# One decoder layer with sparse attention and product-key experts: block 0 of four runs ahead of blocks 1 to 3

### Which function is being tuned?

```python
mod = silu(c) @ w_ada + b_ada
sh1, sc1, g1, sh2, sc2, g2 = split(mod, 6)
h = rmsnorm(x, norm1_g) * (1 + sc1) + sh1
hq, hfp, hi, hg, aq, ak, av, iq, ik, iw, ga, gb = split(h @ w_in)
ya = hgrn2_mix(hq, hfp, hi, hg, ...)          # gated linear recurrence
yb = dsa_mix(q, k, v, iq, ik, iw)             # indexer: relu(iq @ ik), best 128 keys a query, softmax with ALiBi
merged = sigmoid(ga) * (ya @ w_a) + sigmoid(gb) * (yb @ w_b)
x = x + g1 * (merged @ w_out)
h2 = rmsnorm(x, norm2_g) * (1 + sc2) + sh2
# experts: 8 heads, each picks 16 of 16,384 experts for every token by two top-16 lists of 128 keys
qry = (h2 @ wq).reshape(T, 8, 2, 128)
sc = einsum('thpd,hpnd->thpn', qry, subkeys)
eidx, gates = top16 of the 16 x 16 sums of the two top-16 lists, softmax of them
a = gelu(einsum('td,thkd->thk', h2, u[eidx]))
x = x + g2 * einsum('thk,thkd->td', gates * a, v[eidx])
```

### What was edited?

Block 0 gets its own path, with its own buffers. Its attention comes first; its gates, branch products, output product, norm, queries and scores follow at once, before the index projections and the attention of blocks 1 to 3. Its routing (`route0`), dot products (`dots_quarter`) and sums (`add_quarter`) are put in quarters of a head between the pieces of the attention, branch and output stages of the other three blocks, and GpSimd gathers its rows into a ring of 10 rows of its own. The sums of block 0 use stationary operands of 128 x 32: of 128 gathered rows each belongs to one group of 8 tokens, so a gather holds 16 experts of 8 tokens for `v` (the numbers are re-laid by a small matmul, `turn`, and the weights by another, `spread`). The stages of blocks 1 to 3 work on 384 tokens at once in place of 512; their weights come in tiles of 1 MB through two slots, from one packed array. The index mask moves from GpSimd to VectorE, the modulation terms 2 to 5 move ahead of the recurrence, and the transposes of the subkeys are replaced by keys that lie transposed in memory. After this the expert loop runs over three blocks.

```diff
+    RING0 = 10
+    NG = NB - 1
+    TG = NG * P
+    LATER = range(1, NB)
+    COLUMNS = [4 * (n % 4) + n // 4 for n in range(PK)]
...
+    FIRST_ROWS = [("u", 0, k) for k in range(PK)]
+    for head in range(1, PH):
+        for quarter in range(4):
+            FIRST_ROWS += [("u", head, 4 * quarter + k) for k in range(4)]
+            FIRST_ROWS += [("v", head - 1, 4 * quarter + k) for k in range(4)]
+    FIRST_ROWS += [("v", PH - 1, k) for k in range(PK)]
...
         @block.gpsimd
...
+            pool.wait_ge(filled, fills[("out0", 1)] + 1)
+            for head in range(PH):
+                pool.wait_ge(route0_done, head + 1)
+                for quarter in range(4):
+                    gather_u0(head, quarter)
+                    if head:
+                        gather_v0(head - 1, quarter)
+            for quarter in range(4):
+                gather_v0(PH - 1, quarter)
...
-            with pool.Fori(1, NB * PH // 2) as i:
+            with pool.Fori(1, NG * PH // 2) as i:
                 for u in range(2):
                     gather_head(2 * i + u, u)
...
         @block.tensor
...
+            def add_quarter(head, quarter):
+
+                fill_read(pe, ("spread", head))
+                ns = range(4 * quarter, 4 * quarter + 4)
+                number = [FIRST_ROWS.index(("v", head, n)) for n in ns]
+                for m in number:
+                    pe.wait_ge(row0_in[m % RING0], 16 * (m // RING0 + 1))
+                for h in range(2):
+                    for n, m in zip(ns, number):
+                        g, q = COLUMNS[n], slice(32 * (n % 4), 32 * (n % 4) + 32)
+                        last = nc.tensor.matmul(sums[q, h, :], spread[:, 32 * g:32 * g + 32],
+                                                row0(m)[:, 512 * h:512 * h + 512],
+                                                start=head == 0 and quarter == 0,
+                                                stop=head == PH - 1 and quarter == 3)
+                        if h == 1:
+                            last.then_inc(v0_used, 1)
...
+            for b in LATER:
+                for h in range(IH):
+                    s = slice((h % 2) * HD, (h % 2 + 1) * HD)
+                    if h == 0:
+                        fill_read(pe, ("idx_in", 4))
+                    done(product(("I", b, h), [(iqT[s, h // 2, b * P:(b + 1) * P], ikT[s, 0:(b + 1) * P])],
+                                 (b + 1) * P))
+                turn(2 * b)
+                for quarter, key in enumerate(BESIDE[b]):
+                    beside_one(key)
+                    add_quarter(2 * b - 2, quarter)
+                spread_weights(2 * b - 1)
+                heads(b)
+                spread_weights(2 * b)
...
             for j in range(16):
                 if j + 1 < 16:
                     query(j + 1)
                 fill_read(pe, ("qry", j))
                 ps = bank(("sc", j))
-                for b in range(NB):
+                for b in range(NG):
                     last = nc.tensor.matmul(ps[:, b * P:(b + 1) * P], qyT[:, j % 2, b * P:(b + 1) * P], skT[:, j, :],
                                             start=True, stop=True)
                 done(last)
...
         @block.vector
...
+            h2_block(0, x2_0, h2_0)
+            dve.wait_ge(h2_ready, 1)
+
+
+            fill_read(dve, ("sc0", 0))
+            route0(0)
+            route0(1)
+            for quarter in range(4):
+                dots_quarter(0, quarter)
+            weights0(0)
+            fill_read(dve, ("sc0", 3))
+            route0(2)
...
+                for r in range(TOPK // 8):
+                    src = I_t if r == 0 else wk
+                    step(V.max(selw[:, 0:8], src[:, 0:W]))
+                    step(V.match_replace(wk[:, 0:W], selw[:, 0:8], src[:, 0:W], TAKEN))
+                    if r % 4 == 3:
+                        dots_quarter(2 * b - 1, r // 4)
...
+                weights0(2 * b - 1)
+                if 2 * b + 1 < PH:
+                    route0(2 * b + 1)
+                heads(b)
...
+                weights0(2 * b)
+                if 2 * b + 2 < PH:
+                    route0(2 * b + 2)
+
+            for j in range(KD):
+                dve.wait_ge(gate_open, 1 + j // 2 + 1)
+                take(V.tensor_tensor(m1[:, j, :], m1[:, j, :], ready(("ya_wa", j))[:, 0:TG], ALU.mult))
+                if j % 2:
+                    dots_quarter(PH - 1, j // 2)
+            weights0(PH - 1)
```

More of the change, by code:

```diff
@@ L85, in hybrid_hgrn2_dsa_peer_kernel @@
         plan(("qT", b), "A")
+    for n in range(2, 6):
+        for h in range(2):
+            plan(("ada", n, h), "A")
     for b in range(NB):
@@ L241, in hybrid_hgrn2_dsa_peer_kernel, with row, row0 @@
         w_ring = [v3(WR, KD, D, 8192 * s) for s in range(NW)]
-        rows = v3(WR, RING, D)
+        w_small = [WR[:, 2048 * s:2048 * s + 2048] for s in range(2)]
+        def row(slot):
+            at = (slot + RING // 2) % RING * D
+            return WR[:, at:at + D]
+        def row0(number):
+            at = 6144 + number % RING0 * D
+            return WR[:, at:at + D]
         filled = sem("filled")
@@ L437, in _, with slot_empty @@
                                base=0, pattern=[[-1, P]], channel_multiplier=1).then_inc(d_masked, 1)
[L438 to L443, removed]
+            def slot_empty(number):
+                kind, head, k = FIRST_ROWS[number - RING0]
+                if kind == "u":
+                    pool.wait_ge(u0_used, PK * head + k + 1)
+                else:
+                    pool.wait_ge(v0_used, PK * head + k + 1)
@@ new lines, in gather_u0 @@
+            def gather_u0(head, quarter):
+                for k in range(4 * quarter, 4 * quarter + 4):
+                    number = FIRST_ROWS.index(("u", head, k))
+                    if number >= RING0:
+                        slot_empty(number)
+                    pool.indirect_dma_start(
+                        row0(number), None, peer_u[0],
+                        bass.IndirectOffsetOnAxis(ap=ei0[:, head * PK + k:head * PK + k + 1], axis=0))\
+                        .then_inc(row0_in[number % RING0], 16)
@@ new lines, in gather_v0 @@
+            def gather_v0(head, quarter):
+                now = idx_now[:, head % 2 * PK:head % 2 * PK + PK]
+                if quarter == 0:
+                    fill_read(pool, ("turn", head))
+                    pool.tensor_copy(now, ei_v[:, head * PK:(head + 1) * PK]).then_inc(idx0_set, 1)
+                    pool.wait_ge(idx0_set, head + 1)
+                for n in range(4 * quarter, 4 * quarter + 4):
+                    number, g = FIRST_ROWS.index(("v", head, n)), COLUMNS[n]
+                    slot_empty(number)
+                    pool.indirect_dma_start(
+                        row0(number), None, peer_v[0],
+                        bass.IndirectOffsetOnAxis(ap=now[:, g:g + 1], axis=0))\
+                        .then_inc(row0_in[number % RING0], 16)
@@ L584, in _ @@
                 take(("qT", b), qT[:, 4 * b:4 * b + 4, :], quads)
+            for n in range(2, 6):
+                take_ada(n)
             def root(b):
@@ L611, in _, with beside, exp_row @@
             root(NB - 1)
[L612 to L622, removed]
+            for b in range(NB):
+                take(("yaT", b), yaT[:, :, b * P:(b + 1) * P], quads)
+            def beside(b):
+                for key in BESIDE[b]:
+                    take(key, (m1 if key[0] == "ga" else m2)[:, key[1], :], lambda ps: ps[:, 0:TG])
+            def exp_row(b, h):
                 W = (b + 1) * P
+                n = AH * b + h
                 act.wait_ge(z_ready, n + 1)
@@ L649, in _ @@
                          lambda ps: ps[:, 0:W].rearrange("p (a b) -> p a b", a=W // P))
-                    n += 1
-                    if h:
-                        beside(b, h - 1)
-                beside(b, AH - 1)
-                if b == 0:
-                    act.wait_ge(ya_ready, 1)
-                    for b2 in range(NB):
-                        take(("yaT", b2), yaT[:, :, b2 * P:(b2 + 1) * P], quads)
-            take_ada(4)
-            take_ada(5)
+                    if b and h == 0:
+                        take_turn(2 * b + 1)
@@ new lines, in heads @@
+                    if b == 0 and h in FIRST_GATES:
+                        name, half = FIRST_GATES[h]
+                        cols = slice(512 * half, 512 * half + 512)
+                        take(FIRST_GATES[h], (m1_0 if name == "ga0" else m2_0)[:, cols], whole)
+            heads(0)
+            fill_read(act, ("gb0", 1))
+            nc.scalar.activation(XR[:, 0:2 * D], XR[:, 0:2 * D], ACT.Sigmoid).then_inc(gate_open, 1)
+            act.wait_ge(yb_ready, 1)
+            take(("ybT", 0), ybT0, quads)
@@ new lines, in _, with take_q0 @@
+            for h in range(2):
+                take(("mT", h), mT0[:, 4 * h:4 * h + 4, :], quads)
+            act.wait_ge(x_ready, 1)
```

(181 more changed lines are left out.)

774 lines of the change are left out of this document (476 added, 298 removed).

### Where does the old version spend its time?

The page is one execution under the profiler, slowest core; times in us unless marked ns, Lnnn a source line. Parts: engine busy times, 40 slices in busy tenths (PEclk is TensorE's granted clock), DMA queues, the critical chain, the costliest instruction groups (busy, mean ns, idle before and its releaser), DMA issues.

```text
span 2132.2 us, 19546 instructions
## 1 busy us (share of the span) xinstructions
PE 1650.8 (77%) x4256; PEld 774.1 (36%) x4256; DVE 1280.8 (60%) x2916; ACT 424.5 (20%) x990; POOL 1093.8 (51%) x1077
## 2 busy tenths in 40 slices
PE   5999899999999995777656776567775676856676
PEld 2544654544455542333222332223332232322232
DVE  5124568561325666767586767657677676777645
ACT  2122332222021221211112111112111211112110
POOL 0000000000002767777677777777777777777775
PEclk9999989789999998888877888788888787987888
DMA  9124422103222999999999999999999999999998
GB/s 348 50 79 158 158 80 92 66 0 119 109 79 83 332 345 364 386 388 388 402 321 369 395 388 383 380 361 340 391 389 383 378 407 339 385 380 382 346 395 317
DMA packets 172896, 610.56 MB, mean 286 GB/s; under 512 B 22449, under 2 KB 22577, under 8 KB 172849
## 3 DMA queue, kind: packets, MB, share of 16 engines
q0 software_dynamic: 147456, 536.94, 66.4%
q1 hardware_dynamic: 25394, 73.08, 9.1%
HBM read 607.85 MB, written 2.10 MB: 286 GB/s over the span
## 4 chain that ended last, share of the span: by engine, by line
PE 63%; issue 12%; DMA 9%; DVE 8%; POOL 4%; ACT 2%; SPq 0%; POOLq 0%; DVEq 0%; ACTq 0%
PE PS L939 35%; PE PS L747 22%; DMA WR<-in_peer_u,idx_now 8%; POOL WR L459 4%; DVE MODS L1298 3%; PE PS L903 3%; PE PS L753 1%; DVE VG L1157 1%; DVE selw L1156 1%; DMA XR<-in_x 1%; PE PS L927 1%; ACT SM L719 1%; DVE VG L1148 0%; DVE aw L1298 0%; PE PS L771 0%
## 5 line engine op out<-in xcount | busy, mean ns | idle before, releaser
L939 PE MATMUL PS<-WR,SM 128*128 128x512 f32 x2032 | 946.1, 629 | 419.5 <-ACT SM L719 410.8
L1298 DVE CUSTOM_DVE_ANT_0 MODS<-WR,HT 128x1024 f32<-128x1024 f32 x512 | 621.9, 1225 | 237.0 <-DMA WR<-in_peer_u,idx_now 223.7
L939 PEld LDWEIGHTS PS<-WR,SM 128*128 128x128 f32 x2032 | 408.9, 203 | 957.5 <-issue 512.4
L459 POOL DMA_INDIRECT WR<-in_peer_u,idx_now x512 | 543.2, 1061 | 195.3 <-issue 125.6
L459 POOL DMA_INDIRECT WR<-in_peer_v,idx_now x512 | 532.9, 1041 | 172.4 <-issue 144.7
L747 PE MATMUL PS<-HT,WR 128*128 128x512 f32 x464 | 207.3, 607 | 0.0
L712 ACT ACTIVATE aw<-aw 128x16 f32<-128x16 f32 x32 | 6.9, 216 | 991.6 <-DVE aw L1298 991.6
L719 ACT ACTIVATE SM<-ident,aw 128x128 f32<-128x128 f32 x512 | 153.6, 387 | 23.4 <-DVE aw L1304 15.7
L747 PEld LDWEIGHTS PS<-HT,WR 128*128 128x128 f32 x464 | 89.9, 196 | 111.6 <-issue 111.4
L422 POOL MEMSET SM<- 128x512 f32 x1 | 0.5, 524 | 227.9 <-PE PS L753 227.9
L747 PE MATMUL PS<-FQ,WR 128*128 128x512 f32 x256 | 112.6, 593 | 0.0
(11 more groups left out here) (207 smaller groups left out, 1241.9 us busy)
## 6 DMA issues: line engine op xcount, KB each, us to landing
WR<-in_w_in SPq DMA_DIRECT2D x4, 4096.0 KB, 12.9
WR<-in_w_ada SPq DMA_DIRECT2D x4, 4096.0 KB, 13.3
WR<-in_w_ada SPq DMA_DIRECT2D x4, 2048.0 KB, 13.4
WR<-in_peer_wq SPq DMA_DIRECT2D x2, 4096.0 KB, 15.0
WR<-in_peer_u,idx_now POOLq DMA_INDIRECT x512, 5.9
WR<-in_peer_v,idx_now POOLq DMA_INDIRECT x512, 6.4
WR<-in_w_out SPq DMA_DIRECT2D x1, 4096.0 KB, 12.8
WR<-in_w_in SPq DMA_DIRECT2D x1, 3072.0 KB, 13.2
```

The lines of the kernel that those rows point to most:

```text
L459: pool.indirect_dma_start(rows[:, slot, :], None, src[0], bass.IndirectOffsetOnAxis(ap=now[:, k:k + 1], axis=0)).then_inc(arrived[slot], 16)
L939: last = nc.tensor.matmul(sums[:, h, :], diag[:, k, :], rows[:, k, 512 * h:512 * h + 512], start=False, stop=ends and k == ks - 1)
L1298: V.tensor_tensor_reduce(unread[:, k % 2, :], rows[:, slot, :], h2[:, b, :], 1.0, 0.0, ALU.mult, ALU.add, products[:, k:k + 1]).then_inc(u ...
```

### How fast was the old version?

| | before |
|---|---|
| median of 3 runs | 2124.56 us (2115.69 to 2128.52) |
| span of the profiled execution | 2132.2 us |
| PE busy | 1650.8 us, 77% of the span |
| DVE busy | 1280.8 us, 60% |
| POOL busy | 1093.8 us, 51% |
| ACT busy | 424.5 us, 20% |
| indirect gathers | 536.94 MB, 1024 DMAs |
| first gather of a `peer_u` row | 678.3 us |
| first gather of a `peer_v` row | 727.4 us |

### Did it help?

Faster: a run takes 1.6% less time than it did.

| | before | after |
|---|---|---|
| median | 2122.47 us (4 runs) | 2086.76 us (4 runs, 2086.01 to 2094.92) |
| ratio | | 0.9837, 95% interval 0.9807 to 0.9866 |
| span of the profiled execution | 2132.2 us | 2085.5 us |
| first gather of a `u` row by the expert loop | 678.3 us (blocks 0 to 3) | 1000.1 us (blocks 1 to 3) |
| from there to the end | 1453.9 us | 1085.4 us |

The kernel is 36 us, 1.6%, faster by the medians. Between the two profiled executions the difference is 47 us: 369 us left the last stage, and 322 us came in ahead of it.

What follows compares the result with a forecast made beforehand. Transfers were taken to bound the kernel from about 700 us on. Later gathers start at 678 + 264 + 20 = 962 us; with 1097 us behind, 2059 us, less some 8, 2052, rounded to 2055 us; range 1980 to 2135 us.

Steps and rivals of the forecast that it cites:

- The first step: Saturated last stage: block 0's quarter of the gathered bytes, 134 MB at 376 GB/s, leaves it, taking 357 us off 1454 us.
- The second step: Ahead of the later blocks' first gather: 264 us of VectorE and 20 us net are added, moving it from 678 to 962 us.
- 264 us of VectorE's work: Between pieces of the attention: block 0's 128 dot products, 168 us, and routing of eight heads, 96 us.
- 20 us net of TensorE's: TensorE before the later gathers: smaller products save some 80 us, block 0's own products and waits give back about 100.
- the smaller products of three blocks: Gate, branch, output and query products on TensorE: a quarter off them saves some 80 us.
- The third step: Ahead of the later gathers: VectorE's 264 us stand in order between attention pieces, so nearly all count as added.
- The 44 us of one head: Saturated stage: a head takes 300 us x 34 / 229, about 44 us, with 30 us of VectorE in it.
- The 12 us of routing: VectorE's routing per head: 30 us less 21 us for 16 dot products, with its waits about 12 us; 96 for eight.
- strongest way to slower: Before the later gathers: 10-row ring leaves VectorE and TensorE waiting, narrow matmuls cost like wide; adds 120 us, 2175 us.

### Why the forecast had the direction and twice the gain

The forecast was 2055 us, 70 us less than the 2124.6 us measured before it; measured were 2086.8 us, 36 us less than the 2122.5 us of before.

The first step held: block 0's gathers, a quarter of 537 MB, leave the saturated last stage, forecast at 357 us. The part from the first gather of the later blocks to the end went from 1453.9 to 1085.4 us, 369 us less.

The second step was what must be paid ahead of that stage, and its size failed. The forecast took 264 us of VectorE's work (128 dot products and eight routings) and 20 us net of TensorE's, so that the first gather of the later blocks would move from 678 to 962 us. It moved to 1000 us, 322 us later. The term that was mis-sized is TensorE's. It was said to roughly break even, with block 0's row sums fitting beside VectorE's work; less VectorE's 264 us, the cost was 58 us and not 20. The sums themselves are short enough (3.5 us for four rows), but TensorE takes its instructions in order, and it stood 129 us before them waiting for `v` rows. With that wait alone taken away the first gather came at 962.2 us, the forecast figure, and the kernel took 2053.8 us. The exact agreement is luck, because its parts were not those of the forecast: the smaller products of three blocks were to save 80 us, of which only the 34 us behind the yb products can be read off by themselves; block 0's own chain held 31 us of waits for its 1 MB weight tiles, and loading tiles of 128 KB brought the index scores forward by 15 us.

The third step was the reason given for the 264 us, that VectorE's work adds up in series. It has the bookkeeping on its side: VectorE was busy 178 us longer in the shared stage (from the index scores of block 1 to the yb products, 221 us before and 433 us after), and idle only 34 us longer. But as a price of that work it fell short. Cutting 108 us of VectorE's busy time out of the stage gave back only 37 us of it, and 36 us of the kernel, because other limits stand close behind. Where TensorE's wait was gone and the `v` rows were light already, short dot products and light `u` rows together took 66 us off the stage, so a share of the dot products above 37 us is not ruled out there. The 212 us came off one after another, with all edits kept: 36 us with TensorE's wait for `v` rows, 31 us more with the dot products cut to 64 of 1024 columns, 52 us more with every gathered row of block 0 cut from 4 KB to 256 bytes. The last 93 us no run takes apart. VectorE's busy time is 72 us above that before the change there (194 us, of it some 56 us of routing and 35 us of the short dot products), and TensorE's 26 us. In another order the shares would differ; the last two kernels were run once each.

Two readings of the forecast were off and partly made up for each other. A dot product was priced at 1225 + 83 ns, the operation and the read of its sum, 168 us for 128 of them; in the trace after the read runs beside the next operation, and dot products follow each other by 1.15 us, which makes about 150 us. The 44 us of one head in the saturated stage were 300 us x 34 / 229, and 229 stands in no row; the trace before has 214 gathers in those 300 us, 32 to a head, so 45 us. The 12 us of routing that came of it held for five of the eight, from first operation to last; the others took 14, 14 and 17 us, 105 us for all eight against 96.

The forecast's strongest way to slower, 120 us more and so 2175 us, named the right mechanism, a small ring that VectorE and TensorE free in turn, at too high a price, and joined to it a wrong one, that narrow matmuls take as long as wide ones. The narrow matmuls do run beside each other: 16 instructions took 1.85 us at a granted clock of 1.00, and 16 wide ones 6.87 us at the same clock before the change. The ring's part is real: with 8 slots in place of 10, and nothing else changed, VectorE and TensorE had the same work and the kernel took 2139.8 us, slower than before the change.

The main cause of the measured outcome: the change takes 369 us out of a stage that transfers bound, and puts them beside a stage that lasted only 221 us. At 376 GB/s the 127 MB that now move in it need 338 us by estimate, so the gathers could not hide in 221 us even with perfect overlap; with their bytes cut to a sixteenth, in a kernel without TensorE's wait and with short dot products, the stage took 315 us. The ring's round of gather, landing and sum, and VectorE's added work, stretch it on to 433 us: 36 us went with TensorE's wait alone, 37 us with the dot products alone, and 52 us came on with two slots fewer. Ahead of it block 0's own chain of attention, merge, output, queries and first routings stands before the index scores, and they start 144 us later; these 144 us are read from the trace, and of them the runs test only the weight tiles. The 212 and the 144 us, less 34 us that the later products save on 384 tokens in place of 512, are the 322 us that leave a gain of 47 us in the profiled executions and 36 us by the medians.

The Trainium skill, page DMA: Bandwidth & Descriptors, section Bandwidth, names about 358 GB/s as the limit of one core between HBM and SBUF when both cores of a pair stream, and 425 GB/s measured for one core on a 16 MB transfer. In this case one core ran alone, and its transfers ran at 373 to 378 GB/s over stretches of 300 us, between the two.

### What carries over to other kernels?

Before moving transfers beside another stage, divide their bytes by the rate that the saturated stage shows and compare with the length of the receiving stage (here 338 us against 221); what does not fit must stretch it or spill out of it. Then follow one slot of the ring round: issue, landing, use, release. If an in-order engine must meet each landing between pieces of its main work, its waits stop the main work too. So the size of the ring and the place of each consumer in that engine's order can cost as much as the work itself: here two slots cost 53 us, and TensorE's waits 33 us, while 108 us of dot products gave back 36. And before you price added work by its busy time, ask which limit stands next behind it.

### What did the runs show of the hardware?

Four 32-column groups of TensorE run nearly beside each other in f32. The chain of waits after the change has 16 narrow instructions (four rows of 1,024 numbers) and, just before them, wide products at the same clock, 1.00; 48 of 256 columns in 10.36 us are 6.9 us for 16 of 512:

```profile
900.71 10.36 PE PS L1244 x48
911.07 1.85 PE PS L1114 x16
```

The narrow 16 took 1.85 us; 16 wide instructions with 512 columns took 6.87 us in the queries before, 3.7 times as long. The Trainium skill, page TensorE: Matmul & The Clock Gate, Part 3, reports a speedup of 2.38 times for three column tiles; the trace agrees that column tiles overlap, and its 3.7 for four groups is nearer to their number.

In the shared stage the granted clock is 0.75, where it was 0.88 before, and most groups of 16 narrow instructions take 3.3 to 3.6 us, as at the lower of the two levels, 1.2 GHz, against 1.85 us at 2.4 GHz. Before many of them TensorE had stood idle, for up to 14 us: the 16 behind that longest wait took 3.48 us at a granted clock of 0.55, and the 16 wide products right behind them ran at 1.00 again. So the waits seem to cost a second time, in the speed of the sums behind them. Here are the sums alone in the shared stage, after the change and then with the wait for `v` rows taken away (length, busy us of PE and PEld, clock, DMA share, GB/s):

```profile
449.70:882.80 433.10, 85.85 (x448) 16.96 (x448) 0.75 0.80 293
```

```profile
446.80:844.40 397.60, 66.82 (x448) 13.31 (x448) 0.74 0.83 315
```

The same 448 instructions took 19 us less without the wait; they also read a constant in place of the rows, so the 19 us are not the clock's for certain. The clock of the whole stage did not rise with that wait gone, from 0.75 to 0.74. It was 0.83 only with the short dot products and the light rows besides.
